# Nineteen products of the identity matrix at the head of seven stages of a decoder-layer kernel

## What was changed

A helper issues n products with the identity as both operands: 128 x 128 weights, and 512 columns read from the same 128 columns four times. Both are plain float32. The results go to a bank of the PSUM that the stage overwrites later, and nothing reads them. The calls stand at seven places, all in TensorE's list: two products in `project` (so two each in "mem", "qkv" and "pin"), three in `prompt_attention`, three in `mix_out`, three in `cross_attention`, four in `mlp`, nineteen in all. In `project` a wait for the first tile's load stands ahead of them; `cross_attention` and `mix_out` have them behind a wait that was there before.

```diff
--- before.py
+++ after.py
@@ -77,6 +77,13 @@
         if self.sems:
             self.nc.clear_and_free_semaphores(self.sems)
             self.nc.all_engine_barrier()
+
+
+def throwaway_products(nc, bank, ident, n):
+
+    for _ in range(n):
+        nc.tensor.matmul(bank.rearrange("p (a b) -> p a b", a=4), ident[:, :], ident[:, :].unsqueeze(1).broadcast_to([P, 4, P]),
+                         start=True, stop=True)
 
 
 class Chain:
@@ -322,6 +329,8 @@
                         if c % 4 == 3:
                             m.then_inc(s_tr, 1)
 
+                pe.wait_ge(s_x1[0], 16)
+                throwaway_products(nc, acc[1][0][:, :], ident, 2)
                 transposes(0)
                 for j, i in enumerate(tiles):
                     r = rows_of(i)
@@ -1328,6 +1337,7 @@
                     if last:
                         m.then_inc(s_o, 1)
 
+                throwaway_products(nc, psO[:, :, :].rearrange("p a b -> p (a b)"), ident, 3)
                 pe.wait_ge(s_c, 16)
                 pe.wait_ge(s_mr, 2)
                 fill = 0
@@ -1536,7 +1546,7 @@
                         nc.vector.tensor_tensor(dst[HD:P], halves[HD:P, 1], other[HD:P], ALU.add).then_inc(s_od, 1)
 
 
-def mix_out(nc, t, x_of, aT, mT, x, raw, s_w, s_next):
+def mix_out(nc, t, ident, x_of, aT, mT, x, raw, s_w, s_next):
 
 
 
@@ -1613,6 +1623,7 @@
                                                  start=(c == 0), stop=(c == 3))
                     m.then_inc(s_n, 1)
 
+                throwaway_products(nc, acc[0][0][:, :], ident, 3)
                 sums(0)
                 for j in range(NT):
                     r = rows_of(j)
@@ -1933,6 +1944,7 @@
                     m.then_inc(s_so, 1)
 
                 pe.wait_ge(s_pm, 16)
+                throwaway_products(nc, psQ[:, :], ident, 3)
                 for kb in range(n_kb):
                     for h in range(MH):
                         m = nc.tensor.transpose(psT[kb][:, h, :], mem_p[:, kb, h * MD:(h + 1) * MD], ident[:, :])
@@ -2376,6 +2388,7 @@
                         at += r
                     last.then_inc(s_dn, 1)
 
+                throwaway_products(nc, acc[0][0][:, :], ident, 4)
                 n_t = 0
                 for kind, arg, n in plan:
                     if kind in ("x", "f") and n >= 2:
@@ -2736,7 +2749,7 @@
                     t, ident)
             pool_mix(nc, t, ident, yp, mT, w_out_raw, s_w_out)
         x = top.sb("x", [P, NT, DM])
-        mix_out(nc, t, x_of, aT, mT, x, w_out_raw, s_w_out, s_cross_w)
+        mix_out(nc, t, ident, x_of, aT, mT, x, w_out_raw, s_w_out, s_cross_w)
         mix_scope.close()
         up_raw, dn_raw = mlp_raw(w_out_raw)
```

## The program it belongs to

```python
def layer(x):                       # x: 1088 x 1024, tiles of 128 rows
    mem_kv = rms_norm(mem, g_mem) @ w_mkv                  # "mem" stage
    q, kv..., gates, pool_in = rms_norm(x, g1) @ w_in      # "qkv" stage; pool_in in "pin"
    a = nsa_attention(q, kv...)     # compressed, selected and window branches, gated
    m = pool_mix(pool_in)           # causal means of 2, 4, 8, 16 tokens, one small product per group
    x = x + concat(rms_norm(a), rms_norm(m)) @ w_out       # "out" stage
    x = x + cross_attention(rms_norm(x) @ w_mq, mem_kv) @ w_mo      # "cross" stage
    h = relu(rms_norm(x) @ w_up)
    return x + (h * h) @ w_down                            # "mlp" stage
```

## Baseline

| | |
|---|---|
| median of 3 runs | 2049.45 us (2046.32 to 2049.88) |
| the profiled execution, its time | 2052.1 us |
| its span, first to last instruction | 2050.5 us |
| TensorE busy with products | 1813.2 us |
| mean granted clock of TensorE | 0.926 of full speed |

### One profiled run, no edit

One profiled execution on the slowest core, in us unless ns is written; L12 is line 12 of the kernel. 1 busy time (PEld: TensorE's weight loads), 2 busy tenths in 40 slices (PEclk: granted clock), 3 DMA queues, 4 the chain that ended last, 5 costly groups with the idle time before them and its releaser, 6 DMA issues. The chain is left out here.

```text
span 2050.5 us, 26744 instructions
## 1 busy us (share of the span) xinstructions
PE 1813.2 (88%) x9784; PEld 1554.4 (76%) x9784; DVE 1054.6 (51%) x1927; ACT 839.3 (41%) x1698; POOL 199.3 (10%) x356
## 2 busy tenths in 40 slices
PE   5998667888888986869969997999999999999996
PEld 4897664676667775648747885999999999989996
DVE  3532565856778874364343434544446444454444
ACT  4320323446666664232145533433334433344443
POOL 0000402133333330010000000000000000000000
PEclk8998767968999998979979998999999999999998
DMA  4721405300000003240013111333334333353431
GB/s 173 232 90 44 124 10 156 94 9 1 1 1 1 1 1 103 88 168 38 1 62 109 57 42 40 138 123 132 123 123 155 124 123 123 123 177 142 162 125 66
DMA packets 111097, 184.56 MB, mean 90 GB/s; under 512 B 19248, under 2 KB 80112, under 8 KB 110919
## 3 DMA queue, kind: packets, MB, share of 16 engines
q1 hardware_dynamic: 100223, 159.29, 22.8%
q0 software_dynamic: 7408, 23.43, 3.3%
q10 hardware_dynamic: 3360, 0.45, 0.2%
HBM read 174.64 MB, written 12.73 MB: 91 GB/s over the span
## 5 line engine op out<-in xcount | busy, mean ns | idle before, releaser
L2511 DVE TENSOR_TENSOR mlp_dn_lo<-top_w_out_raw,mlp_dn_hi 128x1024 fp32r<-128x1024 f32 x96 | 117.6, 1225 | 299.5 <-ACT mlp_dn_hi L2434 299.5
L2351 PE MATMUL mlp_psU<-mlp_xT_hi,mlp_up_hi 128*128 128x384 f32 (+1 forms) x768 | 254.3, 331 | 5.3 <-DVE mlp_up_lo L2505 5.3
L2351 PE MATMUL mlp_psU<-mlp_xT_lo,mlp_up_hi 128*128 128x384 f32 (+1 forms) x768 | 252.5, 329 | 0.0
L2351 PE MATMUL mlp_psU<-mlp_xT_hi,mlp_up_lo 128*128 128x384 f32 (+1 forms) x768 | 252.4, 329 | 0.0
L2434 ACT CAST mlp_dn_hi<-top_w_out_raw 128x1024 fp32r<-128x1024 f32 x96 | 100.6, 1048 | 267.5 <-PE mlp_acc L2373 187.4
L2373 PE MATMUL mlp_acc<-mlp_dn_hi,mlp_h_hi 128*128 128x512 f32 x512 | 199.6, 390 | 0.0
L2373 PE MATMUL mlp_acc<-mlp_dn_lo,mlp_h_hi 128*128 128x512 f32 x512 | 199.4, 389 | 0.0
L2373 PE MATMUL mlp_acc<-mlp_dn_hi,mlp_h_lo 128*128 128x512 f32 x512 | 199.4, 389 | 0.0
L2351 PEld LDWEIGHTS mlp_psU<-mlp_xT_hi,mlp_up_hi 128*128 128x128 f32 x768 | 145.4, 189 | 9.4 <-issue 3.3
L2351 PEld LDWEIGHTS mlp_psU<-mlp_xT_lo,mlp_up_hi 128*128 128x128 f32 x768 | 145.4, 189 | 3.1
L2351 PEld LDWEIGHTS mlp_psU<-mlp_xT_hi,mlp_up_lo 128*128 128x128 f32 x768 | 145.3, 189 | 0.0
(11 more groups left out here) (408 smaller groups left out, 3996.2 us busy)
## 6 DMA issues: line engine op xcount, KB each, us to landing
top_w_out_raw<-in_w_up SPq DMA_DIRECT2D x48, 1024.0 KB
top_w_out_raw<-in_w_down SPq DMA_DIRECT2D x48, 1024.0 KB
cross_mem<-in_cache_mem_kv SPq DMA_DIRECT2D x8, 1024.0 KB, 4.8
qkv_w_raw<-in_w_in SPq DMA_DIRECT2D x8, 652.0 KB, 6.6
cmpin_raw<-in_cache_cmp_kv SPq DMA_DIRECT2D x36, 128.0 KB, 2.8
mem_w_raw<-in_w_mkv SPq DMA_DIRECT2D x8, 512.0 KB, 4.8
smp_sel<-in_cache_sel_kv SPq DMA_DIRECT2D x32, 128.0 KB
smp_sel<-in_cache_sel_kv POOLq DMA_DIRECT2D x32, 128.0 KB, 2.9
```

Source lines behind the costliest of these rows:

```text
L2351: m = nc.tensor.matmul(psU[n % 2][:, 0:w], a[:, u % 2, c, :], b[:, g % 2, c, 0:w], start=(c == 0 and n_pass == 0), stop=(c == KC - 1 and n ...
L2511: nc.vector.tensor_tensor(dn_lo[:, u % 2], dn_raw[:, k, a, :], dn_hi[:, u % 2].bitcast(F32), ALU.subtract).then_inc(s_dl, 1)
```

## Timing with the edit

Run time stayed within half a per cent, up by 0.27%.

The changed kernel takes 2054.68 us (median of 19 runs, 2048.5 to 2058.39) against 2049.45 for the kernel before (19 runs beside it, 2042.47 to 2054.26). The ratio is 1.0027, with a 95% interval of 1.0017 to 1.0037: slower by 5.2 us in the medians (5.5 by the ratio), and the interval spans 3.5 to 7.6 us. It lies inside the predicted range, 2.2 us above the predicted time, and just beyond the 4.1 us up to which I had called a change the same.

A forecast was written before the change was run, and what follows sets the result against it. TensorE, 88% busy with products, was taken as the bound. Stage terms +0.5, +0.4, -0.4, -0.7, -0.1, +3.9 and -0.5 sum to +3.1 us, on the median 2049.45 giving 2052.5 us; 8-in-10 range 2047.0 to 2056.5.

The forecast's parts named there:

- "cross", +3.9: Head of "cross": uncovered burst behind the memory-key wait costs 4.8 us, faster transposes return 0.9; +3.9 (+2.9 to +5.1).
- The clock is raised too early: Stage heads: bursts raise the clock, but it is at 0.50 again when "out", "cross" and "mlp" start their first products.
- a sign of being wrong: The prediction called itself wrong if the clock is at 1.00 when the first product of "out", "cross" or "mlp" starts.
- Rival D: The raised clock lasts until the real products, halving the low stretches at stage heads: -8 us, or 2041; chance 0.09.
- The hidden stages, -1.7 in "att", "pin", "out" and "mlp": Bursts covered by TensorE's idle time at these heads: "att" -0.7, "pin" -0.4, "out" -0.1, "mlp" -0.5.
- the worst case there: "out": a burst beginning as late as 902.18, wholly at 0.50, pushes the sums' end to 909.8; called hidden.
- "mem" +0.5 and "qkv" +0.4: Transposes start 1.0 us late in "mem", 0.8 in "qkv", less 0.45 won in the transposes at the risen clock.
- within 0.2%: Whole kernel: a change up to 4.1 us counts as the same; chance 0.57, slower 0.34, faster 0.09.
- rival A: The forecast itself: bursts mostly hidden, clock raised too early, "cross" pays; median 2050.0 to 2053.5; chance 0.53.
- E: Whole kernel: nothing is seen, the few microseconds on both sides being equal; 2049.5; chance 0.03.
- B: Transposes do nothing for the clock, so three projections lose their 0.45 each: +4.4, or 2053.9; chance 0.15.
- C: Clock doesn't rise within a burst; "cross" pays 5.1, "mem" 1.0, "qkv" 0.8, no stage wins: +6.9, or 2056.3; chance 0.20.

The follow-up runs named there:

- the fillers: Further identity products in the light work up to the dense products, added in chosen stages; against the kernel before, 0.9973 in "cross" and "mlp" alone, 0.9958 in four stages.
- the run with six: The changed kernel with six identity products instead of three ahead of the key transposes of "cross", its other bursts unchanged: 2058.27 us, 1.0035 to the kernel before.
- the one with the burst moved up: The changed kernel with the three products of "cross" moved ahead of the wait for the memory keys: 2049.48 us, 0.9993 to the kernel before.
- the kernel with fillers in "qkv" and "pin" alone: The kernel before plus identity products only in "qkv" and "pin": four ahead of the first transposes, one behind each of two tiles' transposes; 2046.28 us, 0.9984.

## Afterwards

### Why the prediction was right in its mechanism and short in its sum

**"cross", +3.9.** Right, in both of its parts; both were taken somewhat small. I took 4.8 for the burst and 0.9 back in the chain behind it. Against the stage's opening the key transposes start 5.1 us later, and the chain from them to the first product takes 5.30 us instead of 6.44, 1.1 less: +3.96. The means over kernels give +4.0 for the head; alone on the chip the burst costs +4.7 (2.1 to 7.2).

**The clock is raised too early.** Right. It was at 0.50 at the first dense products of "qkv", "out" and "mlp". It was wrong for "cross", where it still stood at 1.00 for 1.2 us; by my own words that was a sign of being wrong. It is worth half of 1.2 us at most, and in the run with the burst of "cross" alone the same happened. In "pin" the transposes behind the burst ran at 0.50, not at 1.00, and the first products at 1.00. Rival D, a clock that lasts, is refuted for this change, but not as an idea: the fillers show what it is worth when the gap is filled.

**The hidden stages, -1.7 in "att", "pin", "out" and "mlp".** "pin" gave -0.65 (predicted -0.4), but not by the transposes, which took 1.97 as before: its first tile landed 5.21 us behind the opening instead of 5.56, and the second tile's transposes were the quicker ones. Over all kernels it is -0.3 ahead of the first product, and the longer time at 0.50 behind it was in no term of mine. "out" gave +0.02 (-0.1). That it would be hidden did not follow from my working: the worst case there ended at 909.8, 0.2 us behind the product at 909.56. In the trace the burst began 0.15 us behind the opening, not 1.31 as in that case, and its records ran at 1.00 (592 ns). "att" was mis-sized, the largest miss of the four: -0.13 instead of -0.7. The raised clock reached into its light transposes and was down at 428.1, before the scores. "mlp" kept its -0.79 ahead of the first product and lost 0.36 behind it, where its low stretch grew from 4.9 to 5.8 us: -0.4 instead of -0.5.

**"mem" +0.5 and "qkv" +0.4.** The single traces say -0.5 and 0, but all traces together say +0.3 and +0.2: the right way, at about half the size. In the profile of "mem" the identity landed 0.4 us sooner than the sum of issue and transfer had said (5.37, not 5.75), the clock rose within the burst, and the transposes took 1.04 us instead of 1.94 and the first product came 0.48 us sooner. In the six profiles with this burst the identity landed at 5.37 to 5.91, 5.65 in the mean, and the transposes ended at 9.6 to 11.3 against 10.0 to 10.2 without it. In "qkv" the transposes were 1.0 us late against the opening, but the products wait for VectorE's `w_lo`, and that was not later: TensorE idles 1.40 us there instead of 0.64. I had said that nothing takes the delay back from 54.20 on. Most of it was taken up ahead of that, in this wait.

**The sum.** The six stages beside "cross" were predicted at -0.8 and came to +0.4 (-2.3 to +3.1) on the chip, "cross" at +3.9 and came to +4.7. Both misses point the same way and neither is beyond its interval; together they are about the 2.1 us between +3.1 and +5.2, whose interval begins at +3.5, so the sum was too small. The two traces sum to +2.2, the means over kernels to +3.8. Whether the change's true size is nearer 3.5 or 7 these runs do not settle, and no trace places what lies beyond +3.8.

**The chances.** This is where I was off: 0.57 went to "within 0.2%", since the forecast of +3.1 lay 1 us inside the bound of 4.1. The result is 1.1 beyond it, and also beyond the 2053.5 at which my rival A ended, though A's mechanism is the one that the runs show. With a range of +2.9 to +5.1 on the main term alone, "slower" deserved about as much as "same".

**The rivals.** E, nothing seen: refuted by the interval, which begins at +3.5. B: refuted, by the clock that rose in transposes alone. C: its +6.9 is inside the interval of the time, but its mechanism is not what happened, though it came nearer than I thought: in "cross" the clock rose only within the last record, and the key transposes were 5.03 us late, of C's 5.1. What C left out is the 1.1 won in the chain behind. In the run with six the added three cost 0.9 us each, so the clock does rise within a longer burst.

### What to carry to other kernels

Warm-up work is free only in idle time that ends by a wait which it doesn't stand behind: put it ahead of the wait, not behind. It is worth something only if it runs on until the dense work begins, since a clock raised earlier is mostly gone by then: in this kernel 19 products in bursts cost 5.2 us, and 26 put ahead of the waits and spread up to the dense work, in four stages only, won 8.6. And where the next bound of a stage is another engine, a fast start may turn into a longer wait, as in "out" (0.59 to 1.71 us), so try each stage by itself, the versions side by side. Last, a profile is one execution: "mem" had the opposite sign in one pair of traces and in the mean of twelve.

### What the runs showed of the hardware that I had not expected

- Transposes of float32 tiles by themselves raised the granted clock, within the 4.92 us that 28 of them took.
- At the start of the program the clock rose within the first burst: its four records end at 8.77, and the eight transposes at 8.61 already ran at the full clock, 1.04 us. This is read from durations: the granted clock reads 1.00 over the first 14 us of every trace, beside slow records too. In the six kernels with this burst the eight took 1.03 to 1.10 us in four and 1.77 and 1.92 in two.
- The life of a raised clock without work varies: in the kernel with six products it fell 2.8 us behind the last product of "out" (1026.3 to 1029.1), in the one with the burst moved up 2.2 us behind the end of that burst (1032.74 to 1034.96), and there it had survived the 2.82 us of idleness ahead of the burst.
- The same instructions met the clock in different states: from the first product of "cross" on, the first 20 us had 8.5 us at 0.50 in the kernel before, and 3.4 in the kernel with fillers in "qkv" and "pin" alone, which has the instructions of before there.
